# Expert weights loaded as whole matrices, and each quad's gates, ups and downs run without a break

## What was changed

Each expert matrix is loaded by one transfer of 2 MB (16 KB in a partition) in place of half matrices of two experts (8 KB each). Gates, ups and downs of a quad each run through all their blocks, and the downs of a quad end before the gates of the next begin. The fourth down matrix goes into the buffer of the first gate matrix once the gates are through, and the first gate matrix of the next quad is loaded there after the downs. The first quad's gates still come in halves. In the last quad the downs come as rows 0 and 1 of each expert (1 MB pieces), and then rows 2 and 3 in two column halves of four 512 KB pieces each. The waits of VectorE for scaling move to the end of a quad. Of longer runs of removed lines only the first two are shown below; they stand in the kernel above.

```diff
@@ -179,15 +179,12 @@
         late_up = [arena[:, k * KD * F:(k + 1) * KD * F] for k in range(2)]
         gate_slot = [expert_slot[0][:, :], expert_slot[1][:, :], late_up[0], late_up[1]]
         up_slot = [expert_slot[k][:, :] for k in (2, 5, 3, 6)]
-        down_slot = [late_gate[:, 0, :], late_gate[:, 1, :], expert_slot[4][:, :]]
-
...
+        down_slot = [late_gate[:, 0, :], late_gate[:, 1, :], expert_slot[4][:, :], gate_slot[0]]
+
+        gate_w = [ap.rearrange("p (j f) -> p j f", j=KD) for ap in gate_slot]
+        up_w = [ap.rearrange("p (j f) -> p j f", j=KD) for ap in up_slot]
+        down_w = [ap.rearrange("p (j d) -> p j d", j=KF) for ap in down_slot]
+        first_gate_w = [ap.rearrange("p (k j f) -> p k j f", k=2, j=UJ) for ap in gate_slot]
...
@@ -226,8 +223,9 @@
         ring_full = [sem(f"ring_full{i}") for i in range(RING)]
         gate_full = [sem(f"gate_full{i}") for i in range(NG)]
         up_full = [sem(f"up_full{i}") for i in range(NG)]
-        down_full = [sem(f"down_full{i}") for i in range(3)]
+        down_full = [sem(f"down_full{i}") for i in range(QE)]
         last_full = [sem(f"last_full{i}") for i in range(2)]
+        last_rows_full = sem("last_rows_full")
...
@@ -377,25 +375,19 @@
                 sp.dma_start(ring[n % RING][:, :].rearrange("p (j f) -> p j f", j=KD),
                              rows[:, :, u * U:(u + 1) * U]).then_inc(ring_full[n % RING], 16)
 
-            UW = UJ * F
-
...
+            def load_gate(k, ex):
+                sp.dma_start(gate_slot[k], expert_view(gate_rows, ex)).then_inc(gate_full[k], 16)
+
+            def load_up(k, ex):
+                sp.dma_start(up_slot[k], expert_view(up_rows, ex)).then_inc(up_full[k], 16)
+
+            def load_down(k, ex):
+                sp.dma_start(down_slot[k], expert_view(down_rows, ex)).then_inc(down_full[k], 16)
 
             def load_first_gate(u):
-                sp.dma_start(slot2(gate_slot[u]), in_rows(gate_rows, first_two(u), u)).then_inc(gate_full[u], 16)
-
-            def load_first_up(u):
-                sp.dma_start(slot2(up_slot[u]), in_rows(up_rows, first_two(u), u)).then_inc(up_full[u], 16)
+                sp.dma_start(gate_slot[u].rearrange("p (k n) -> p k n", k=2),
+                             gate_rows[u % 2 * 2:u % 2 * 2 + 2][:, :, u // 2 * UJ * F:(u // 2 + 1) * UJ * F]
+                             .rearrange("e p n -> p e n")).then_inc(gate_full[u], 16)
 
             for u in (0, 1):
                 sp.wait_ge(*unit_used(NU - RING + u))
@@ -405,49 +397,59 @@
             sp.wait_ge(pv_done, 1)
             sp.wait_ge(yT_conv, 1)
             load_first_gate(3)
-            for u, k in enumerate((2, 5, 3, 6)):
-                sp.wait_ge(*unit_used(NU - RING + k))
...
+            for k, n in enumerate((2, 5, 3, 6)):
+                sp.wait_ge(*unit_used(NU - RING + n))
+                load_up(k, k)
             sp.wait_ge(*unit_used(NU - RING + 4))
-            load_down(2, first_two(0), 2)
+            load_down(2, 2)
             sp.wait_ge(x1_ready, 2 * TT)
-            load_down(0, first_two(0), 0)
+            load_down(0, 0)
             sp.wait_ge(acc_open, 1)
             sp.wait_ge(xn_ready, 2 * TT)
-            load_down(1, first_two(1), 0)
+            load_down(1, 1)
             sp.wait_ge(more_ready, 1)
             more = sp.value_load(more_i[0:1, 0:1], min_val=0, max_val=MAX_PASS - 1)
 
-            with sp.Fori(0, more * QUADS + QUADS - 1) as i:
-                def two(ahead, u):
...
+            def down_and_gates(i):
+                here, there = (i % QUADS) * QE, ((i + 1) % QUADS) * QE
+                sp.wait_ge(in_used, i * (2 * NG) + 2)
+                load_down(3, here + 3)
+                load_gate(1, there + 1)
+                sp.wait_ge(in_used, i * (2 * NG) + NG)
+                for k in (2, 3):
+                    load_gate(k, there + k)
+                return there
+
+            def first_gate(i, there):
+                sp.wait_ge(down_used, i * KF + KF)
+                load_gate(0, there)
+
+            def ups(i, there):
+                sp.wait_ge(in_used, i * (2 * NG) + 2 * NG)
+                for k in range(QE):
+                    load_up(k, there + k)
+
+            with sp.Fori(0, more * QUADS + QUADS - 2) as i:
+                there = down_and_gates(i)
+                ups(i, there)
+                first_gate(i, there)
+                for k in range(3):
+                    load_down(k, there + k)
+
+            i = more * QUADS + QUADS - 2
+            there = down_and_gates(i)
+            first_gate(i, there)
+            ups(i, there)
+            for k in range(QE):
+                if k == 3:
+                    sp.wait_ge(in_used, (i + 1) * (2 * NG) + NG)
+                sp.dma_start(down_w[k][:, 0:2, :],
+                             down_rows[E - QE + k].rearrange("p (j d) -> p j d", j=KF)[:, 0:2, :]
+                             ).then_inc(last_rows_full, 16)
             for n in range(2):
-                sp.wait_ge(in_used, last_quad * (2 * NG) + 2)
-                for k in range(2):
-                    sp.dma_start(last_w[n][:, k, :, :],
-                                 down_rows[E - 2 + k].rearrange("p (j d) -> p j d", j=KF)
+                for k in range(QE):
+                    sp.dma_start(down_w[k][:, 2:4, n * 512:(n + 1) * 512],
+                                 down_rows[E - QE + k].rearrange("p (j d) -> p j d", j=KF)
                                  [:, 2:4, n * 512:(n + 1) * 512]).then_inc(last_full[n], 16)
...
@@ -745,65 +747,69 @@
                 return mm(ps_acc[:, b * 512:(b + 1) * 512], placeT[:, t * P:(t + 1) * P],
                           y_sb[:, n * 512:(n + 1) * 512], start=False, stop=last_quad, skip_group_check=True)
 
-            def expert_in(dst, w, h):
-                for jj in range(UJ):
-                    j = h * UJ + jj
+            def expert_in(dst, w):
+                for j in range(KD):
                     for k in range(QE):
                         last = mm(dst[SLOTS * k:SLOTS * (k + 1), :], xgT[:, j, SLOTS * k:SLOTS * (k + 1)],
-                                  w[2 * h + k // 2][:, k % 2, jj, :], start=(j == 0), stop=(j == KD - 1))
-                last.then_inc(in_used, 2)
...
+                                  w[k][:, j, :], start=(j == 0), stop=(j == KD - 1))
+                last.then_inc(in_used, NG)
 
             def gate_all(q, landed):
+                for k in range(QE):
+                    pe.wait_ge(gate_full[k], landed)
+                pe.wait_ge(hidT_ready, q + 1)
+                pe.wait_ge(xg_lo, q + 1)
+                pe.wait_ge(xg_hi, q + 1)
+                expert_in(ps_gate, gate_w)
+
+            def gate_first():
+                pe.wait_ge(hidT_ready, 1)
+                pe.wait_ge(xg_lo, 1)
                 for h in range(2):
-                    gate_half(q, h, landed)
+                    pe.wait_ge(gate_full[2 * h], 16)
+                    pe.wait_ge(gate_full[2 * h + 1], 16)
+                    if h:
+                        pe.wait_ge(xg_hi, 1)
+                    for jj in range(UJ):
+                        for k in range(QE):
+                            last = mm(ps_gate[SLOTS * k:SLOTS * (k + 1), :],
+                                      xgT[:, h * UJ + jj, SLOTS * k:SLOTS * (k + 1)],
+                                      first_gate_w[2 * h + k // 2][:, k % 2, jj, :],
+                                      start=(h * UJ + jj == 0), stop=(h * UJ + jj == KD - 1))
+                    last.then_inc(in_used, 2)
+
+            def up_all(q, landed):
+                for k in range(QE):
+                    pe.wait_ge(up_full[k], landed)
+                pe.wait_ge(placeT_ready, q + 1)
+                expert_in(ps_up, up_w)
 
             def expert_out(j, n, w):
                 for k in range(QE):
                     last = mm(ps_xy[SLOTS * k:SLOTS * (k + 1), n * 512:(n + 1) * 512],
-                              hidT[:, j, SLOTS * k:SLOTS * (k + 1)], w(k),
+                              hidT[:, j, SLOTS * k:SLOTS * (k + 1)], w[k][:, j, n * 512:(n + 1) * 512],
                               start=(j == 0), stop=(j == KF - 1))
                 return last
 
-            def down_half(h, landed):
-                first, second = (0, 1) if h == 0 else (2, 0)
...
+            def down_all(q, landed):
                 pe.wait_ge(hidT_ready, q + 2)
                 pe.wait_ge(xg_lo, q + 2)
                 pe.wait_ge(xg_hi, q + 2)
-                down_half(0, landed)
+                for k in range(QE):
+                    pe.wait_ge(down_full[k], landed)
+                for j in range(KF):
+                    for n in range(2):
+                        last = expert_out(j, n, down_w)
+                last.then_inc(down_used, KF)
 
             def gather_next(q):
                 pe.wait_ge(pick_ready, q + 2)
                 gather_blocks(range(0, KD // 2)).then_inc(gather_done, 1)
```

(68 more changed lines are left out.)

## The computation

```python
def hier_moe(h, wg, bg, we, be, w_gate, w_up, w_down):
    """Two-level routing: top-1 expert group, then top-2 experts inside it. h: (B,S,D)."""
    ...
    for gi in range(N_GROUPS):
        a = jnp.einsum('nd,edf->nef', t, w_gate[gi])
        u = jnp.einsum('nd,edf->nef', t, w_up[gi])
        hid = jax.nn.silu(a) * u * combine[:, gi, :, None]
        out = out + jnp.einsum('nef,efd->nd', hid, w_down[gi])
    return out.reshape(B, S, D)

def reference(...):
    for l in range(DEPTH):
        ...
        x = x + gate_m * mixer(h, positions, w_in[l], conv_w[l], conv_b[l],
                               beta_ret[l], beta_conv[l], w_out[l])
        h = rms_norm(x, norm_ffn_g[l]) * (1.0 + scale_f) + shift_f
        x = x + gate_f * hier_moe(h, ...)
    return rms_norm(x, norm_final_g)
```

## Baseline

| | |
|---|---|
| median time | 643.6 us |
| the profiled execution: its time, its span | 649.53 us, 647.8 us |
| mean granted clock of TensorE | 0.855 |
| TensorE busy | 468.2 us (72%) |
| VectorE, ScalarE busy | 199.9 us (31%), 62.2 us (10%) |
| moved | 247.91 MB, mean 383 GB/s |
| transfers of the queue, as a share of 16 engines' span | 95.1% |
| chain that ended last | PE 49%, DMA 35%, issue 10% |

### Its profile

The page is one execution under the profiler, slowest core; times in us unless marked ns, Lnnn a source line. Parts: engine busy times, 40 slices in busy tenths (PEclk is TensorE's granted clock), DMA queues, the critical chain, the costliest instruction groups (busy, mean ns, idle before and its releaser), DMA issues.

```text
span 647.8 us, 6411 instructions
## 1 busy us (share of the span) xinstructions
PE 468.2 (72%) x2613; PEld 217.5 (34%) x2613; DVE 199.9 (31%) x336; ACT 62.2 (10%) x123; POOL 10.2 (2%) x54
## 2 busy tenths in 40 slices
PE   1689999999988966757754595667566466945675
PEld 0244888475464411411311141114123111411121
DVE  1056648689962520202101120202031002102003
ACT  3140011031221100100000010001000000101002
POOL 3020000000000000000000000000000000000000
PEclk9979999999999977967788887679787767877887
DMA  9999997959499999999999999999999999999981
GB/s 307 387 324 386 387 387 267 358 219 423 163 409 386 423 419 415 424 421 421 408 422 422 422 423 422 422 416 423 423 421 423 421 421 418 424 422 421 421 319 65
DMA packets 53023, 247.91 MB, mean 383 GB/s; under 512 B 5619, under 2 KB 5643, under 8 KB 28686
## 3 DMA queue, kind: packets, MB, share of 16 engines
q1 hardware_dynamic: 53006, 247.68, 95.1%
HBM read 246.63 MB, written 1.05 MB: 382 GB/s over the span
## 4 chain that ended last, share of the span: by engine, by line
PE 49%; DMA 35%; issue 10%; SPq 3%; DVE 2%; ACT 1%; DVEq 0%; ACTq 0%
DMA ring<-in_expert_w_gate 26%; PE ps L752 19%; PE ps L566 9%; PE ps L554 7%; PE ps L779 5%; PE ps L665 4%; DMA ring<-in_ada_w 3%; DMA ring<-in_expert_w_down 3%; DMA ring<-in_expert_w_up 3%; SPq L413 1%; PE ps L739 1%; PE ps L745 1%; PE ps L537 1%; PE ps L545 1%; SPq L431 1%
## 5 line engine op out<-in xcount | busy, mean ns | idle before, releaser
L752 PE MATMUL ps<-ring,arena 128*32 128x512 f32 x768 | 129.5, 836 | 110.6 <-DMA ring<-in_expert_w_gate 39.9
L752 PEld LDWEIGHTS ps<-ring,arena 128*32 128x32 f32 x768 | 33.3, 147 | 204.8 <-issue 203.1
L779 PE MATMUL ps<-late_gate,arena 128*32 128x512 f32 x368 | 54.3, 594 | 8.2 <-DVE arena L1401 8.2
L752 PE MATMUL ps<-arena 128*32 128x512 f32 x256 | 42.0, 815 | 24.7 <-issue 24.7
L566 PE MATMUL ps<-late_gate,ring 128*128 128x256 f32 x256 | 56.7, 380 | 0.0
L1384 DVE TENSOR_SCALAR arena<-arena 128x512 f32<-128x512 f32 x8 | 3.4, 426 | 164.6 <-ACT arena L1003 164.6
L566 PEld LDWEIGHTS ps<-late_gate,ring 128*128 128x128 f32 x256 | 48.2, 190 | 7.6 <-issue 1.1
L554 PE MATMUL ps<-ring,late_gate 128*128 128x512 f32 x96 | 43.9, 614 | 2.0 <-ACT late_gate L926 2.0
L1083 DVE SCALAR_TENSOR_TENSOR part<-ring,cvec,part 128x512 f32<-128x512 f32 x48 | 36.1, 751 | 1.6
L779 PE MATMUL ps<-ring,arena 128*32 128x512 f32 x144 | 31.3, 658 | 3.7 <-DMA ring<-in_expert_w_down 3.7
L739 PEld LDWEIGHTS ps<-arena,xn 128*128 128x128 f32 x256 | 30.8, 201 | 7.0 <-issue 6.4
(11 more groups left out here) (207 smaller groups left out, 326.6 us busy)
## 6 DMA issues: line engine op xcount, KB each, us to landing
ring<-in_expert_w_up SPq DMA_DIRECT2D x32, 2048.0 KB, 32.5
late_gate<-in_expert_w_down SPq DMA_DIRECT2D x23, 2048.0 KB, 15.4
ring<-in_expert_w_gate SPq DMA_DIRECT2D x16, 2048.0 KB, 23.7
arena<-in_expert_w_gate SPq DMA_DIRECT2D x16, 2048.0 KB, 32.1
ring<-in_ada_w SPq DMA_DIRECT2D x12, 2048.0 KB, 17.1
ring<-in_expert_w_down SPq DMA_DIRECT2D x8, 2048.0 KB, 19.3
ring<-in_w_in SPq DMA_DIRECT2D x7, 2048.0 KB, 17.5
ring<-in_w_out SPq DMA_DIRECT2D x2, 2048.0 KB, 10.0
```

The source lines that it names most:

```text
L752: last = mm(dst[SLOTS * k:SLOTS * (k + 1), :], xgT[:, j, SLOTS * k:SLOTS * (k + 1)], w[2 * h + k // 2][:, k % 2, jj, :], start=(j == 0), s ...
L779: last = mm(ps_xy[SLOTS * k:SLOTS * (k + 1), n * 512:(n + 1) * 512], hidT[:, j, SLOTS * k:SLOTS * (k + 1)], w(k), start=(j == 0), stop=(j ...
```

## Expected

The prediction took the kernel to be bound by transfers where the change acts, with the byte count unchanged. It summed 643.6 - 5.5 (tail) + 0.5 (2 KB pieces) + 0.7 (possible stall) - 1 (rate) to 638.5 us, range 632 to 644.5.

## Timing with the edit

The edit saved 1.4% of the run time.

The changed kernel takes 635.47 us (median of four runs, 634.86 to 638.21), the kernel before 643.88 us (four runs, 643.48 to 645.96): 8.4 us less. The ratio is 0.9861, with a 95% interval of 0.9831 to 0.9891.

The account below looks back on a forecast made before the run.

Parts of the forecast that it names:

- the tail: Behind the last byte: first column half complete 2 MB ahead, its matmuls and part of its scatter earlier; 4 to 6 us off.
- the rate: Expert stream: 427 GB/s estimated for 16 KB pieces if the queue makes them, up to 5 us less, chance one in three.
- No stalls: Quad's gates: 9.7 us against 15 us of queued downs; last turn but one: some 32 us against 35 us of queued bytes.
- a possible stall: Last turn but one, first gate waiting for a whole down run: up to 1.5 us, entered in the sum as 0.7 us.
- their 0.45 us: Last downs: 2 MB more of them go in 2 KB pieces, costing 0.45 us more, entered in the sum as 0.5.

## Looking back

### Why the prediction was right, and where two of its terms were off

The forecast was 638.5 us, and 635.5 us was measured: faster, as said. The direction and both reasons held, but the two gains were sized the wrong way round: the tail was booked at 5.5 us and gave about 2, the rate was booked at 1 us and gave about 7. That the sum came within 3 us is in good part luck, as the two errors nearly cancel. (The terms as written, 643.6 - 5.5 + 0.5 + 0.7 - 1, come to 638.3 us, and a chance of one in three on 5 us is 1.7 us, not 1.)

**The main cause is the size of the pieces in which the expert weights are read.** The expert stage is bound by its stream, whose 16 engines are full (a share of 1.01) before and after. Pieces of 16 KB run at 428 GB/s, pieces of 8 KB at 420. About 170 MB (81 matrices) come in these pieces once the stream is full: 404.5 us at 420 GB/s and 396.9 us at 428, 7.6 us less. The changed kernel with 8 KB pieces put back took 642.34 us, 6.9 us more than the 635.47 us of the change (two sessions); with the old tail the same step (16 to 8 KB, the last downs loaded as in the kernel before) was 637.52 to 645.24 us, 7.7 us in one session. With 4 KB pieces and the order of the change it moved 409 GB/s and took 652.9 us, longer than the kernel before. In the changed kernel itself the last downs that come in 8 KB pieces, from one expert at a time, move at 420 GB/s; so it is the size of the piece and not the number of experts in a transfer.

One of the two terms that were mis-sized is the rate. The prediction drew the right line through 2 KB pieces at 387 GB/s and 8 KB at 421 and got 427 GB/s for 16 KB (428 was measured), but it doubted whether the queue makes 16 KB pieces, gave this one chance in three and booked 1 us. Even its "up to 5 us" was short of the 7 to 8 us measured: from 421 to its own 427 GB/s the same 170 MB already give 5.7 us. In time per piece on one engine (piece size x 16 / rate) the four sizes give 84.7 ns (2 KB at 387), 160.2 ns (4 KB at 409), 312 ns (8 KB at 420) and 612 ns (16 KB at 428). A line through the first and last has 9.3 ns for each piece and 36.82 ns for each 1,000 bytes, and gives 160 ns and 311 ns for the two between. So the runs fit a fixed cost per piece; what the engine does in that time they don't show.

For a limit of this kind the Trainium skill, "DMA: Bandwidth & Descriptors", section "Where 436 GB/s comes from", names a ceiling of 435.2 GB/s for the 16 ports. The traces agree: drawn out to pieces without end, the line gives an estimate of 16,000 / 36.82 = 434.5 GB/s. The same page of the Trainium skill, section "Why small descriptors are slow (HBM only)", has a fixed overhead for each packet; the 9.3 ns above agree in kind, and here it still shows in the step from 8 to 16 KB.

**The tail, the other mis-sized term, was worth 1.6 to 2.3 us by the profiles and 2.0 to 2.9 us by the medians, not 4 to 6.** The prediction took from the old profile 10.6 us of work behind the last wait and let the first column half's share vanish. Two things were wrong in it. The last wait of the old chain was for the first column half only, which was complete before the last byte, so the 4.8 us of its work (at the high clock) already ran beside the end of the stream in part: with the old last transfers put back it began 2.1 us before the last byte, and the second half's matmuls started 2.7 us after that byte, against 0.5 us in the changed kernel. And the old profile had TensorE at the low clock there (3.67, 3.75 and 2.34 us where the high clock gives 1.97, 1.95 and 1.90), which a second profile of the same kernel had in the first group only. That low clock is also part of why the profiled spans differ by 13.5 us where the medians differ by 8.4.

**No stalls, as predicted.** Under the new order a quad's gates have to end while three downs are still on their way. The gates took 9.5 us (predicted 9.7: low clock, then high), with three downs of 4.9 us each queued behind the first gate matrix. In the last turn but one the downs ended 29.2 us after the start of the gates (predicted some 32), and the stream had no gap: 426 GB/s from 575 to 580 us. The 0.7 us held for a possible stall were not needed. The 2 KB pieces in the last downs ran at 387 GB/s, as was taken for their 0.45 us; in the profiles with 2 MB more of them the last byte came 0.6 us later beside 16 KB pieces, and no later beside 8 KB ones (0.1 us earlier).

**The order by itself is neutral.** With 8 KB pieces and the old last transfers but the new order, the kernel took 645.24 us against 644.52 us, a ratio of 0.9987 (0.9967 to 1.0007). TensorE's busy time fell from 468.2 to 425.6 us with the order alone (2,613 matmul records in both), and none of that shows in the time, as TensorE waits for the stream.

From the kernel with 8 KB pieces, the old last transfers and the new order to the changed one the medians fall from 645.24 to 635.47 us, 9.8 us: 7.7 us for the pieces and then 2.0 us for the tail, or 2.9 us for the tail and then 6.9 us for the pieces. Of the 9.8 us, 0.7 us is what the order alone seems to cost and 0.6 us the difference between the two medians of the kernel before (644.52 and 643.88), neither of them clear of the scatter; that leaves the 8.4 us measured.

### What to carry to other kernels

Where the DMA share is at 1 and the bytes can't be cut, look at the size of the contiguous pieces: divide the rate out to a time per piece for two sizes in the same trace, and the line tells what a third will give. Here going from 8 to 16 KB was still worth 1.9% of the stream. Before a tail read from one profile is booked as a gain, ask what the last wait waited for and at which clock the matmuls behind it ran: a second profile of the same kernel had another clock there.

### What the runs showed that was not expected

The time of a full transfer engine was a line in the size of its pieces over a factor of eight: 387, 409, 420 and 428 GB/s for 2, 4, 8 and 16 KB. Two profiled executions of the kernel before gave 649.53 and 649.54 us by different ways: one with an issue ahead of the full expert stream 2.8 us earlier and the low clock through the tail, the other with the late start and the low clock in one group only. And TensorE started the last downs at the low clock after 3.4 and 3.7 us of idle time, at the high one after 2.67 and 1.25 us (8 KB and 16 KB pieces, both with the new order and the old tail).
